# Two sets of decay factors and a split return of corner blocks in a bidirectional scan; routing ranks from running sums; three tiles of the last stage on TensorE

### What does this kernel compute?

```python
def step(S, w, kk, kka, k, v):                      # scan, each of 8 heads, both directions
    s_kk = jnp.einsum("bhvk,bhk->bhv", S, kk)
    return S * w[:, :, None, :] - s_kk[..., None] * kka[:, :, None, :] + v[..., None] * k[:, :, None, :]

g_w, g_i = lax.top_k(jax.nn.softmax(grp_logits, axis=-1), 1)          # routing
e_w, e_i = lax.top_k(jax.nn.softmax(sel, axis=-1), TOP_K_IN_GROUP)
weights = g_w * (e_w / jnp.sum(e_w, axis=-1, keepdims=True))

y = y + combine[:, e:e + 1] * (hid @ p["w_down"][e])                  # sum over the experts
x = x + gate2 * rms_norm(y, g_post2)                                  # last stage
```

### Which lines change?

In the scan `e1`, `e2` and `ag` get two buffers each, and ScalarE waits for the `prep` of two passes back rather than of one. The turn of the `zr` blocks moves from ScalarE to GpSimd. The corner blocks leave in one transfer of 128 partitions rather than four of 64, nobody waits for it in the same pass, and they come back in the next pass in twelve transfers (four for the chunk's first pass, eight for the other three) instead of one. In the routing VectorE makes running sums of the one-hots, and one matmul with ones stands for all earlier tiles. In the last stage tiles 2, 4 and 6 are mixed by TensorE with diagonal matrices of weights, the sum times the gain goes to a tile `zg` once its squares are read, and scaling and residual are one VectorE instruction; GpSimd does nothing there.

```diff
-                e1 = sb(c5, "e1", [P, 2, CH])
-                e2 = sb(c5, "e2", [P, 2, P])
-                ag = sb(c5, "ag", [P, 2, P])
+                e1 = [sb(c5, f"e1_{i}", [P, 2, CH]) for i in range(2)]
+                e2 = [sb(c5, f"e2_{i}", [P, 2, P]) for i in range(2)]
+                ag = [sb(c5, f"ag_{i}", [P, 2, P]) for i in range(2)]
...
                     def iteration(g, now, past, ahead, new):            # GpSimd
                         if g >= -2 and g % J == 2 and g + 2 < G:
                             c = (g + 2) // J
+                            gp.wait_ge(s_bl[c % 2], 256 * (c // 2 + 1))
+                            gp.tensor_copy(zz[c % 2][0:64, 0, :, :], zr[c % 2][0:64, :, :].rearrange("p a b -> p b a")).then_inc(S["zw"], 1)
                             for k in range(1, BB - 1):
                                 substitute(c, k)
...
-                        dve.wait_ge(s_mc[c % 2], 16 * (c // 2 + 1))
+                        if j:
+                            dve.wait_ge(s_mc[c % 2], 128 * (c // 2 + 1))
+                        else:
+                            dve.wait_ge(s_mf[c % 2], 64 * (c // 2 + 1))
...
                     def freed(e):                                       # ScalarE
-                        if e:
-                            act.wait_ge(S["prep"], e)
-                            if e <= AHEAD:
-                                act.wait_ge(S["lowv"], e)
+                        if e >= 2:
+                            act.wait_ge(S["prep"], e - 1)
+                            if e <= AHEAD + 1:
+                                act.wait_ge(S["lowv"], e - 1)
...
                     def corners(c):                                     # SyncE
                         sp.wait_ge(S["zd"], c + 1)
-                        for y in range(2):
-                            for d in range(2):
-                                sp.dma_start(scratch["corner"][c, y ^ d, d].rearrange("h j (b r) i -> (h j b) (r i)", b=NB),
-                                             zz[c % 2][64 * d:64 * d + 64, y, :, :].rearrange("p r i -> p (r i)")).then_inc(S["turn"], 16)
-                        sp.wait_ge(S["turn"], 64 * (c + 1))
+                        sp.dma_start(scratch["corner"][c].rearrange("y d h j (b r) i -> (d h j b) y (r i)", b=NB),
+                                     zz[c % 2][:, :, :, :].rearrange("p y r i -> p y (r i)")).then_inc(S["turn"], 16)
+
+                    def corners_back(c):
+                        sp.wait_ge(S["turn"], 16 * (c + 1))
                         if c >= 2:
                             sp.wait_ge(S["ft"], J * (c - 1))
-                        sp.dma_start(mc[c % 2][:, :, :, :, :].rearrange("p a b c e -> p (a b c) e"),
-                                     scratch["corner"][c].rearrange("a d h j p i -> p (a d h j) i")).then_inc(s_mc[c % 2], 16)
+                        for part, js in enumerate((slice(0, 1), slice(1, J))):
+                            for z in range(2):
+                                for d in range(2):
+                                    src = scratch["corner"][c, z ^ d, d, :, js].rearrange("h j p i -> p h j i")
+                                    dst = mc[c % 2][:, z, 2 * d:2 * d + 2, js, :]
+                                    if part == 0:
+                                        sp.dma_start(dst.rearrange("p h j i -> p (h j) i"), src.rearrange("p h j i -> p (h j) i")).then_inc(s_mf[c % 2], 16)
+                                    else:
+                                        for h in range(2):
+                                            sp.dma_start(dst[:, h, :, :], src[:, h, :, :]).then_inc(s_mc[c % 2], 16)
...
                         if g >= -2 and g + 2 < G:
                             low_back(g + 2)
+                        if g >= -1 and g % J == 3 and g + 1 < G:
+                            corners_back((g + 1) // J)
...
                 for t in range(TL):                                     # routing, TensorE
                     pe.matmul(psR[:, t, :], tri0, oh[:, t, :], start=True, stop=(t == 0))
-                    for s in range(t):
-                        pe.matmul(psR[:, t, :], ones, oh[:, s, :], start=False, stop=(s == t - 1))
-                for t in range(TL):
-                    last = pe.matmul(psC[:, :], ones, oh[:, t, :], start=(t == 0), stop=(t == TL - 1))
-                last.then_inc(s_rk, 1)
+                    if t:
+                        if t == 1:
+                            pe.wait_ge(s_su, 1)
+                        pe.matmul(psR[:, t, :], ones, sums[:, t - 1, :], start=False, stop=True)
+                pe.matmul(psC[:, :], ones, sums[:, TL - 1, :], start=True, stop=True).then_inc(s_rk, 1)
...
+                dve.tensor_copy(sums[:, 0, :], oh[:, 0, :])
+                ch.link(dve.tensor_tensor(sums[:, 1, :], oh[:, 0, :], oh[:, 1, :], ALU.add))
+                for t in range(2, TL - 1):
+                    ch.link(dve.tensor_tensor(sums[:, t, :], sums[:, t - 1, :], oh[:, t, :], ALU.add))
+                dve.tensor_tensor(sums[:, TL - 1, :], sums[:, TL - 2, :], oh[:, TL - 1, :], ALU.add).then_inc(s_su, 1)
...
+            ON_PE = (2, 4, 6)                                           # last stage
...
+            @block.tensor
+            def _(pe):
+                for i, t in enumerate(ON_PE):
...
+                    for n in range(2):
+                        for k in range(2):
+                            last = pe.matmul(psZ[i % 3][:, n, :], dg[:, t, k, :], yp[t][:, k, n * 512:(n + 1) * 512],
+                                             start=(k == 0), stop=(k == 1))
+                    last.then_inc(s_mix, 1)
...
+                def gained(t):
+                    dve.wait_ge(s_sq, t + 1)
+                    dve.tensor_tensor(zg[t % 2][:, :], mixed(t), g2row[:, :], ALU.mult).then_inc(s_zg, 1)
+
+                def added(t):
+                    dve.wait_ge(s_std, t + 1)
+                    ch.link(dve.reciprocal(rs[:, t, 2:3], rs[:, t, 1:2]))
+                    dve.wait_ge(s_zg, t + 1)
+                    dve.scalar_tensor_tensor(out=x1[:, t, :], in0=zg[t % 2][:, :], scalar=rs[:, t, 2:3],
+                                             in1=x1[:, t, :], op0=ALU.mult, op1=ALU.add).then_inc(s_res, 1)
+
                 mix(0)
+                gained(0)
                 for t in range(TL):
                     if t + 1 < TL:
-                        mix(t + 1)
...
+                        if t + 1 not in slot:
+                            mix(t + 1)
+                        if t:
+                            dve.wait_ge(s_res, t)
+                        gained(t + 1)
+                    added(t)
-
-            @block.gpsimd
-            def _(gp):
-                for t in range(TL):
-                    gp.wait_ge(s_y, t + 1)
-                    gp.tensor_tensor(x1[:, t, :], x1[:, t, :], yp[t][:, 0, :], ALU.add).then_inc(s_res, 1)
```

More of the change, by code:

```diff
@@ L880, in program @@
                 s_y = sem(c5, "s5_yd")
-                s_cu, s_lo, s_la, s_bl, s_mc = (
-                    [sem(c5, f"s5_{n}{i}") for i in range(2)] for n in ("cu", "lo", "la", "bl", "mc"))
+                s_cu, s_lo, s_la, s_bl, s_mc, s_mf = (
+                    [sem(c5, f"s5_{n}{i}") for i in range(2)] for n in ("cu", "lo", "la", "bl", "mc", "mf"))
                 def cols(tile, l, side):
@@ L931, in spent, with shifted @@
                         eng.wait_ge(S["s3"], p - TC * J + 1)
-                def shifted(first, other):
-                    base = e1[:, 0, 0:P]
+                def shifted(e, first, other):
+                    base = e1[e % 2][:, 0, 0:P]
                     return bass.AP(base.tensor, base.offset + first, [[base.ap[0][0], P], [CH + other - first, 2], [1, P]])
@@ L975, in prep @@
                             gp.wait_ge(S["dec"], e + 1)
-                            gp.tensor_tensor(a_[:, :, 0, :], both(J + j, c), shifted(0, 1), ALU.mult)
+                            gp.tensor_tensor(a_[:, :, 0, :], both(J + j, c), shifted(e, 0, 1), ALU.mult)
                             if e >= NBK:
@@ L980, in prep @@
                         if e >= AHEAD:
-                            gp.tensor_tensor(b_[:, :, 0, :], both(J + j, c), ag[:, :, :], ALU.mult).then_inc(S["pch"], 1)
+                            gp.tensor_tensor(b_[:, :, 0, :], both(J + j, c), ag[e % 2][:, :, :], ALU.mult).then_inc(S["pch"], 1)
+                        if e:
+                            gp.wait_ge(S["prep"], e)
                         for d in range(2):
-                            last = gp.tensor_scalar(km[:, d, :], ag[:, d, :], vec3[:, 20 + 4 * d + j:21 + 4 * d + j],
+                            last = gp.tensor_scalar(km[:, d, :], ag[e % 2][:, d, :], vec3[:, 20 + 4 * d + j:21 + 4 * d + j],
                                                     omk[:, 4 * d + j:4 * d + j + 1], ALU.mult, ALU.add)
@@ L987, in prep @@
                             gp.wait_ge(S["pch"], e - AHEAD + 1)
```

(90 more changed lines are left out.)

### What did one profiled run look like?

The page is one execution under the profiler, slowest core; times in us unless marked ns, Lnnn a source line. Parts: engine busy times, 40 slices in busy tenths (PEclk is TensorE's granted clock), DMA queues, the critical chain, the costliest instruction groups (busy, mean ns, idle before and its releaser), DMA issues. The chain is left out here.

```text
span 1807.9 us, 24672 instructions
## 1 busy us (share of the span) xinstructions
PE 1471.4 (81%) x8761; PEld 1201.2 (66%) x8761; DVE 1078.5 (60%) x1476; ACT 720.2 (40%) x1250; POOL 585.2 (32%) x830
## 2 busy tenths in 40 slices
PE   3859999599763889999999999599964999999940
PEld 1448887588542778888988888345544787777730
DVE  1359888225272556555655565456634898888827
ACT  1241112111233445444544443122310887878724
POOL 0051111200115665556445530111100344343415
PEclk8879999799675899999999999899965999999975
DMA  9811110220233323323232221531141799999825
GB/s 366 326 47 47 35 35 12 70 73 0 102 141 74 74 57 71 71 59 71 60 70 59 60 52 31 193 131 58 53 175 68 267 373 375 366 355 344 342 97 218
DMA packets 203820, 247.63 MB, mean 137 GB/s; under 512 B 77780, under 2 KB 160568, under 8 KB 190904
## 3 DMA queue, kind: packets, MB, share of 16 engines
q1 hardware_dynamic: 192560, 224.47, 36.8%
q0 software_dynamic: 9664, 17.32, 2.6%
q10 hardware_dynamic: 1480, 4.31, 0.6%
HBM read 212.33 MB, written 51.55 MB: 146 GB/s over the span
## 5 line engine op out<-in xcount | busy, mean ns | idle before, releaser
L554 DVE SCALAR_TENSOR_TENSOR kvr<-zp,convw,kvr 128x1024 f32 (+1 forms) x96 | 140.5, 1464 | 12.7 <-DVE kvr L554 1.1
L472 PE MATMUL psZ<-hl,wh 128*128 128x512 f32 (+1 forms) x360 | 125.4, 348 | 0.0
L1671 PE MATMUL ps6Y<-wo,oT 128*128 128x512 f32 x256 | 114.3, 605 | 3.2 <-issue 2.1
L438 POOL TENSOR_TENSOR wl<-wr,wh 128x1024 fp32r<-128x1024 f32 x15 | 39.9, 2658 | 238.2 <-ACT wh L496 238.2
L627 PE MATMUL psA<-wa,hT 128*128 128x256 f32 x512 | 113.1, 385 | 2.8 <-DMA wa<-in_w_in 2.8
L627 PEld LDWEIGHTS psA<-wa,hT 128*128 128x128 f32 x512 | 98.8, 193 | 17.1 <-DMA wa<-in_w_in 3.2
L2145 PE MATMUL ps8G<-whi,hgTh 128*128 128x512 f32 x264 | 107.8, 408 | 0.9 <-DVE wgul L2251 0.9
L2147 PE MATMUL ps8G<-whi,hgTl 128*128 128x512 f32 x264 | 105.0, 398 | 0.0
L2146 PE MATMUL ps8G<-wgul,hgTh 128*128 128x512 f32 x264 | 104.8, 397 | 0.0
L2251 DVE TENSOR_TENSOR wgul<-wgu,whi 128x2048 fp32r<-128x2048 f32 x33 | 75.7, 2294 | 42.3 <-ACT whi L2198 42.3
L1250 DVE COPY_PREDICATED xl<-cst,ps5T 128x256 f32<-128x256 uint32 x120 | 52.9, 441 | 75.2 <-PE ps5T L1050 75.2
(11 more groups left out here) (348 smaller groups left out, 4110.7 us busy)
## 6 DMA issues: line engine op xcount, KB each, us to landing
wgu<-in_w_gate SPq DMA_DIRECT2D x33, 1024.0 KB, 7.4
wgu<-in_w_up SPq DMA_DIRECT2D x33, 1024.0 KB, 16.1
wd<-in_w_down SPq DMA_DIRECT2D x33, 1024.0 KB, 16.9
wm<-in_w_mod SPq DMA_DIRECT2D x12, 2048.0 KB, 15.3
scratch_low<-lTe SPq DMA_DIRECT2D x40, 256.0 KB, 2.3
lTa<-scratch_low SPq DMA_DIRECT2D x40, 256.0 KB, 2.9
yp<-scratch_ypair SPq DMA_DIRECT2D x16, 512.0 KB, 11.0
wr<-in_w_in SPq DMA_DIRECT2D x15, 512.0 KB, 4.0
```

Source lines behind the costliest of these rows:

```text
L472: pe.matmul(psZ[b][:, q, at:at + n], wh[b][:, k, :], lo, start=False, stop=False)
L554: ins = dve.scalar_tensor_tensor(out=og, in0=src, scalar=w, in1=og, op0=ALU.mult, op1=ALU.add)
L1671: last = pe.matmul(psY[:, n, :], oT[t % 2][:, k, :], wo[:, k, n * 512:(n + 1) * 512], start=(k == 0), stop=(k == KT - 1))
```

### How fast was the old version?

| what | value |
|---|---|
| median of 3 runs | 1812.41 us |
| profiled execution, its own time | 1809.7 us |
| its span | 1807.9 us, 24672 instructions |
| mean granted TensorE clock | 0.89 of full |
| busy: PE / DVE / ACT / POOL | 1471.4 / 1078.5 / 720.2 / 585.2 us |
| stretch 532 to 580 us (the first operands and corners of the scan): PE busy, clock | 17.77 of 48 us, 0.50 |
| stretch 580 to 1135 us (passes of the scan): PE busy | 501.22 of 555 us |
| stretch 1337 to 1397 us (routing, first gather): PE busy, clock | 27.75 of 60 us, 0.50 |
| stretch 1397 to 1752 us (experts): PE busy, clock | 322.19 of 355 us, 0.97 |
| stretch 1753 to 1808 us (last stage): DVE busy | 34.17 of 55 us |
| longest idle time of DVE before `inv` L1300, until `mc` came from DRAM | 14.71 us, once, ending at 584.23 us |
| waits of PE in 600 to 1120 us, by who ended them | ACT `tc` 28.9 us in 10; POOL `bk` 6.9 us in 2 |
| waits of ACT on POOL `rk` L998 in 600 to 1120 us | 56.2 us in 12 |
| DVE `yp` L2426 (mix), L2436 (scale), each x8 | mean 1276 and 2969 ns |
| POOL `x` L2443 (add) x8 | mean 3076 ns |

### What did the forecast say?

It took TensorE to bound ordinary scan passes and the experts, and savings in three successive stretches to add: scan 49 plus fill 6, routing 11.4, last stage 9.4, 76 us in all, so 1737 us, range 1722 to 1762.

### What happened to the run time?

New time over old: 0.9639, so faster.

| | before | after |
|---|---|---|
| median | 1812.55 us (4 runs) | 1747.62 us (4 runs, 1744.09 to 1749.22) |
| ratio | | 0.9639, 95% interval 0.9616 to 0.9662 |
| span of the profiled execution | 1807.9 us | 1747.4 us |
| mean granted TensorE clock | 0.89 | 0.904 |
| busy: PE / DVE / ACT / POOL | 1471.4 / 1078.5 / 720.2 / 585.2 us | 1467.8 / 1074.2 / 717.6 / 570.3 us |

The account below looks back on a forecast made before the run.

Parts of the forecast that it names:

- The scan's term, 49 us: Scan passes: with two sets ScalarE no longer waits for GpSimd's `prep`; 49 of the 53 us lost in long passes return.
- the 4 us left for GpSimd's lateness: Early scan passes of 10.2 us: GpSimd itself late by some 2 us, so 49 of 53 us come back.
- The fill, the stretch before the first pass, 6 us: Before the scan's first pass: same single set and a 14.71 us wait for the corners; shorter by some 6 us.
- Transfers off the path: Scan: twelve small return transfers take about 5 us of SyncE's queue within a pass of 13 us, delaying nothing.
- The way to a slower kernel that the forecast named: Scan: returns each holding SyncE's queue about 2.3 us, 28 us a chunk, give near 1920 us; chance of slower 0.03.
- Routing, 11.4 us: Routing: of the 18.21 us wait for the ranks 11.4 us go; the TensorE-bound experts behind move up whole.
- Last stage, 9.4 us: Last stage: five tiles take about 5.1 us, three 2.6 us; VectorE ends near 1795 instead of GpSimd's 1804.3: 9.4 us.

### Why was the prediction right, and which of its terms were too large?

The forecast was 1737 us, in a range of 1722 to 1762; the kernel took 1747.62 us. The direction was right, and so was the mechanism of most of the gain; of a sum of 76 us the medians show 65 and the two profiles 60.5. Two terms were too large, and one source of the gain was not seen.

**The main cause.** Of the 60.5 us, 40.3 are in the passes of the scan, and nearly all of those in the fourth pass of each chunk, 18.48 us before and 13.28 us after in chunks 2 to 7. There TensorE had stood idle for 3.53 us for a `tc` of ScalarE, ScalarE for 5.34 us for GpSimd's `prep`, and GpSimd, earlier, for 3.82 us for a copy of ScalarE. Two parts of the change break that ring at different places, and the chip shows that either is nearly enough: with the two sets of decay factors alone the kernel took 1769.36 us, 41.6 less than before (37.7 in the passes of its trace); with the new corner traffic alone 1778.99 us, 32.0 less (31.5 in the passes); and with nothing but the one small copy moved from ScalarE to GpSimd 1784.3 us, 28.4 less (31.8 in the passes). The forecast named the first and put nothing in the passes down to the moved copy, which was a miss of the reading: the idle time of GpSimd before its first corner instruction stood in the trace of before.

**The scan's term, 49 us: too large, and the step that failed.** The forecast took the loss of all eight long passes, 53 us, and left 4 us of it, "as in the early passes GpSimd itself would be late by some 2 us". The six later fourth passes came back whole, 32.7 us, and other passes gave 1.8 us more. But the two passes at the start of chunk 1 took 29.80 us after against 29.92 before, and the two at chunk 2 26.42 against 32.15. TensorE's waits for GpSimd's `bk` there, 3.30 and 3.55 us, already stood in the trace of before, longer than the 2 us allowed for. With 10.2 us to a pass, GpSimd's corners of 11.8 us, turn and copy included, bring its `bk` 2.83 us too late for TensorE in chunk 1. Behind that an `inv` of VectorE (the expansion of the corner blocks), beside GpSimd's next operations, takes 3.24 instead of 0.68 us and makes a second gap of 2.38 us, behind which the matmuls are slow (1.19 us for a group that takes 0.68). In chunk 2 the slow ones come right behind the first gap of 2.46 us. How such a chain falls differs between executions: in another profile with the same scan the two pairs of passes took 25.99 and 28.19 us. There the clock fell within a first gap of 2.84 us and no second gap came; here the first gap of 2.83 us left the clock at full, and the second came. With eight of the fourteen elimination steps left out in those two chunks alone, the passes fell to 20.50 and 22.4 us and the kernel took 1736.7 us in its one run. So the step that failed is the 4 us left for GpSimd's lateness: the mechanism was named, but sized at less than its first gap, and of the 20.2 us that these four passes had lost 14.3 did not come back.

**The fill, the stretch before the first pass, 6 us: right in size** (5.79 us). It took both parts: with the two sets alone the fill became 2.4 us shorter, with the corner traffic alone 3.7 us, and with only the copy moved 0.6 us.

**Transfers off the path: right.** The twelve small returns took 6.1 to 7.0 us of SyncE's queue for a chunk, where 5 were expected, and none after the fill was waited for. The way to a slower kernel that the forecast named, 2.3 us of that queue for each return, did not come: the median issue took 0.46 to 0.49 us. With the two sets alone VectorE still waited five times for the old single return, 5.1 us, though the passes with such a wait were hardly longer than those without; what the new transfers are shown to be worth is the 3 us of the fill.

**Routing, 11.4 us: right** (11.13 us). From the one-hots to the read of the ranks it took 19.57 us before and 8.44 after. With the old scan and the new routing and last stage the kernel took 1795.76 us, 15.2 less than before with an interval of 10.7 to 19.2, which holds the 18.7 us of the traces and not the 7.6 of a last stage alone: the experts behind moved up whole.

**Last stage, 9.4 us: too large, by 1.8 in the two profiles and by 3.6 where the change acts.** It was 7.63 us shorter, but 1.8 of these lie ahead of the first `mix`, which came late in the profile before (7.93 us behind the first load, against 6.2 to 6.4 in three other kernels with the same last stage). From the first `mix` on it gained 5.8 us. With no tile on TensorE the stage took 42.07 us from the first `mix`, against 42.4 to 43.0 for the old one in four profiles and 37.15 for the new: so the three tiles are worth 4.9 us, and taking the add off GpSimd at most 0.9, since the VectorE tiles that no longer contend wait for the squares instead, 5.10 us each where the old ones took 4.48.

**The rest.** The untouched stretches before the scan and between scan and routing were 4.1 us longer in the profile after. Over the profiles of all eight kernels they vary by themselves, from 537.8 to 540.0 us and from 206.4 to 212.0; what makes them vary stays open.

### What carries over to other kernels?

Where engines wait for each other in program order, follow the ring all the way round before costing its parts: look at who idles before the engine that is late, for a small instruction in the wrong queue may cost as much as a missing buffer, and gains of two cures of one loss do not add. Cost a late operand by everything that comes behind it (the slower clock, the phases of other engines that shift), read its size from the trace where it already stands there, and do it for the shortest pass, where the slack is least.

### What did the runs show of the hardware?

- 4096 pieces of 64 bytes came back in one transfer in 4.5 us from issue (median), and as twelve transfers in 2.0 us each, their issues taking 6.1 to 7.0 us of SyncE's queue.
